# Merge stage of a hybrid decoder step: the attention, gated and state-space projections computed as three products of rounded parts and remainders, their weights loaded through one buffer

## The diff under test

The three products become three float32r products each: rounded weights by rounded input, rounded weights by the input's remainder, and the weights' remainder by rounded input, all added in PSUM. ScalarE makes the rounded parts by a copy, VectorE the remainders by a subtraction. The weights come in four chunks each through one buffer (raw); a matrix's load starts once the remainders of the one before are made. Two more PSUM banks serve the transposes, the gate of each late attention unit moves among the gelu steps, and the loads of the first eight gates, of w_out and of x move behind other waits. Cut to its core:

```diff
@@ -178,6 +178,9 @@
 AT_END = 53168
 AT_X2_END = AT_XM + TILES * D
 LOCAL = AT_END - AT_LOCAL
+
+ROUNDED = {"weights": (AT_LOCAL, 2 * 4 * D), "glu_weights": (AT_KT, 2 * 4 * D), "heads": (AT_Z4, 2 * 4 * TOK),
+           "y": (AT_XM, 2 * 4 * TOK), "glu": (AT_LOCAL + 2 * 4 * D, 2 * 4 * TOK)}
 
...
@@ -1598,17 +1601,24 @@
     sig = Region(c.arena, AT_Z4, AT_SSM).take([P, 16, TOK])
     w_out = Region(c.arena, AT_KT, AT_XM).take([P, KD, D])
     late = Region(local, 0, 3072)
-    w_glu = region.take([P, 4, D])
-    w_ssm = region.take([P, 4, D])
+    def halves(name):
+        at, size = ROUNDED[name]
+        return Region(c.rounded[name], 0, size).take([P, 2, 4, size // 8])
+
+    attn_hl = glu_w_hl = ssm_hl = None
+    attn_hl = ssm_hl = halves("weights")
+    glu_w_hl = halves("glu_weights")
+    aT_hl = halves("heads")
+    yT_hl = halves("y")
+    glu_hl = halves("glu")
+    region.pos += 8192
     c.x2 = x = Region(c.arena, AT_XM, AT_X2_END).take([P, TILES, D])
     h = late.take([P, 2, D])
     hT = late.take([P, KD, P])
-    w_attn = Region(c.arena, AT_X2_END, AT_LOCAL).take([P, 4, D])
-    glu = Region(local, region.pos, LOCAL).take([P, 4, TOK])
+    raw = Region(c.arena, AT_X2_END, AT_LOCAL).take([P, 4, D])
     y = region.take([NCH, CH, SW])
     route = Region(local, 13312, LOCAL)
     tmp = region.take([P, 2, 2, 512])
-    yT = region.take([P, 4, TOK])
     g_ffn = small.take([P, D])
     w_route = small.take([P, KD, 36])
     b_route = small.take([P, 36])
@@ -1675,15 +1685,19 @@
     earlier_ready = sem("earlier_ready")
     EARLY = 2
     LG_BANK = [4] * EARLY + [6] * (TILES - EARLY)
+    w_hi, w_lo, a_hi, a_lo, yt_lo, glu_raw, glu_hi = (
+        sem("m_w_hi"), sem("m_w_lo"), sem("a_hi"), sem("a_lo"), sem("yt_lo"), sem("glu_raw"), sem("glu_hi"))
+    raw_in = [wa_in, wg_in, ws_in]
+    weights = [attn_hl, glu_w_hl, ssm_hl]
+    YT_BANK = (4, 5, 0, 1)
+    PAIRS = ((0, 0), (0, 1), (1, 0))
     NY = GROUPS // 4
     ATTN_AFTER = [[], [0, 1, 2, 3, 4], [5, 6, 7, 8, 9], [10, 11, 12, 13, 14, 15]]
...
 
     def sync(sp):
-        sp.dma_start(w_attn[:], c.d["w_attn"]).then_inc(wa_in, 16)
+        for k in range(4):
+            sp.dma_start(raw[:, k], c.d["w_attn"][:, k]).then_inc(wa_in[k], 16)
         sp.dma_start(sig[:, 8:16], c.d["sig"][8:16].rearrange("m p t -> p m t")).then_inc(gate_a_in, 16)
-        sp.dma_start(w_glu[:], c.d["w_glu"]).then_inc(wg_in, 16)
-        sp.dma_start(w_ssm[:], c.d["w_ssm"]).then_inc(ws_in, 16)
-        sp.dma_start(sig[:, 0:8], c.d["sig"][0:8].rearrange("m p t -> p m t")).then_inc(sig_in, 16)
         sp.dma_start(g_ffn[:], c.d["g_ffn"]).then_inc(rt_in, 16)
         sp.dma_start(w_route[:], c.d["w_route"]).then_inc(rt_in, 16)
         sp.dma_start(b_route[:], c.d["b_route"]).then_inc(rt_in, 16)
@@ -1691,9 +1705,17 @@
             sp.dma_start(c.sets[s][p], c.d["w_exp"][s, p]).then_inc(c.piece_in[s][p], 16)
 
         piece(0, 0)
-        sp.wait_ge(y_ps, NY)
+        sp.wait_ge(w_lo, 4)
+        for k in range(4):
+            sp.dma_start(raw[:, k], c.d["w_glu"][:, k]).then_inc(wg_in[k], 16)
+        sp.wait_ge(w_lo, 8)
+        for k in range(4):
+            sp.dma_start(raw[:, k], c.d["w_ssm"][:, k]).then_inc(ws_in[k], 16)
+        sp.wait_ge(attn_ps, 16)
+        sp.dma_start(sig[:, 0:8], c.d["sig"][0:8].rearrange("m p t -> p m t")).then_inc(sig_in, 16)
+        sp.wait_ge(w_lo, 12)
+        sp.wait_ge(glu_ps, 16)
         sp.dma_start(w_out[:], c.d["w_out"]).then_inc(wo_in, 16)
-        sp.wait_ge(attn_ps, 16)
         sp.dma_start(x[:, 0:4], c.d["x"][0:SEQ].rearrange("(i p) d -> p i d", p=P)).then_inc(x_in, 16)
         sp.dma_start(x[0:64, 4], c.d["x"][SEQ:TOK]).then_inc(x_in, 16)
         piece(0, 1)
...
@@ -1714,6 +1736,12 @@
         sp.wait_ge(m_ready, 1)
         piece(2, 4)
 
+    def yt_turned(n):
+        return c.ps[:, YT_BANK[n % 4], 0:4 * NCH].rearrange("p (t k) -> p t k", t=4)
+
+    def yt_part(n, part):
+        return yT_hl[:, part, n // 2].rearrange("p (k t) -> p t k", t=CH)[:, 4 * (n % 2):4 * (n % 2) + 4]
+
     def gpsimd(pool):
         pool.wait_ge(y_ps, NY)
@@ -1731,16 +1759,23 @@
                                     bounds_check=TOK - 1, oob_is_err=False).then_inc(c.rows_in[q], 16)
 
     def tensor(pe):
+        def product(out, w, col, moving, t, ready=None):
+
+            for k in range(4):
+                if ready is not None:
+                    pe.wait_ge(w_lo, ready + k + 1)
+                for a, (s, m) in enumerate(PAIRS):
+                    mm = pe.matmul(out, w[:, s, k, col * P:(col + 1) * P], moving[:, m, k, t],
+                                   start=k == 0 and a == 0, stop=k == 3 and a == 2)
+            return mm
+
         def attn_unit(u):
             m, t = u // 2, slice(u % 2 * HALF, (u % 2 + 1) * HALF)
             if u == 0:
-                pe.wait_ge(wa_in, 16)
+                pe.wait_ge(a_lo, 1)
             if u >= 2:
                 pe.wait_ge(attn_done, u - 1)
-            for k in range(4):
-                mm = pe.matmul(c.ps[:, 6 + u % 2, 0:HALF], w_attn[:, k, m * P:(m + 1) * P], c.aT[:, k, t],
-                               start=k == 0, stop=k == 3)
-            mm.then_inc(attn_ps, 1)
+            product(c.ps[:, 6 + u % 2, 0:HALF], attn_hl, m, aT_hl, t, 0 if u == 0 else None).then_inc(attn_ps, 1)
 
         for pair in range(NY // 2):
             if pair >= 2:
...
@@ -1762,34 +1797,28 @@
                 attn_unit(u)
         pe.wait_ge(y_done, NY)
         for n in range(8):
-            if n >= 2:
-                pe.wait_ge(yt_out, n - 1)
+            if n >= 4:
+                pe.wait_ge(yt_lo, n - 3)
             for a in range(4):
                 t = 4 * (n % 2) + a
-                mm = pe.transpose(c.ps[:, 4 + n % 2, a * NCH:(a + 1) * NCH], y[:, t, n // 2 * P:(n // 2 + 1) * P],
+                mm = pe.transpose(c.ps[:, YT_BANK[n % 4], a * NCH:(a + 1) * NCH], y[:, t, n // 2 * P:(n // 2 + 1) * P],
                                   c.k("ident")[0:NCH, 0:NCH])
             mm.then_inc(yt_ps, 1)
         pe.wait_ge(yt_out, 8)
-        pe.wait_ge(wg_in, 16)
+        pe.wait_ge(yt_lo, 8)
         for u in range(8):
             j, t = u // 2, slice(u % 2 * HALF, (u % 2 + 1) * HALF)
             if u >= 2:
-                pe.wait_ge(glu_done, u - 1)
+                pe.wait_ge(glu_raw, u - 1)
             for e in range(2):
-                for k in range(4):
-                    mm = pe.matmul(c.ps[:, 2 * e + u % 2, 0:HALF], w_glu[:, k, (4 * e + j) * P:(4 * e + j + 1) * P],
-                                   yT[:, k, t], start=k == 0, stop=k == 3)
-                mm.then_inc(glu_ps, 1)
+                product(c.ps[:, 2 * e + u % 2, 0:HALF], glu_w_hl, 4 * e + j, yT_hl, t,
+                        4 if u == 0 and e == 0 else None).then_inc(glu_ps, 1)
         pe.wait_ge(glu_done, 8)
-        pe.wait_ge(ws_in, 16)
         for u in range(16):
             m, t = u // 2, slice(u % 2 * HALF, (u % 2 + 1) * HALF)
             if u >= 2:
                 pe.wait_ge(proj_done, u - 1)
-            for k in range(4):
-                mm = pe.matmul(c.ps[:, 4 + u % 2, 0:HALF], w_ssm[:, k, m * P:(m + 1) * P], glu[:, k, t],
-                               start=k == 0, stop=k == 3)
-            mm.then_inc(proj_ps, 1)
+            product(c.ps[:, 4 + u % 2, 0:HALF], ssm_hl, m, glu_hl, t, 8 if u == 0 else None).then_inc(proj_ps, 1)
         pe.wait_ge(proj_done, 16)
         pe.wait_ge(wo_in, 16)
         def turn(t):
@@ -1866,23 +1895,41 @@
                 act.wait_ge(y_tanh, n - 1)
             act.activation(tmp[0:NCH, n % 2, 0], c.ps[0:NCH, n % 4, :], ACT.Square).then_inc(sq_done, 1)
 
+        def split_hi(n, k):
+            act.wait_ge(raw_in[n][k], 16)
+            act.activation(weights[n][:, 0, k], raw[:, k], ACT.Copy).then_inc(w_hi, 1)
+
+        act.activation(aT_hl[:, 0], c.aT[:], ACT.Copy).then_inc(a_hi, 1)
         square(0)
         for n in range(NY):
+            if n == 1:
+                for k in range(4):
+                    split_hi(0, k)
             if n + 1 < NY:
                 square(n + 1)
             act.wait_ge(u_ready, n + 1)
             if n >= 2:
                 act.wait_ge(y_done, n - 1)
             act.activation(tmp[0:NCH, n % 2, 1], tmp[0:NCH, n % 2, 0], ACT.Tanh, scale=GELU_B).then_inc(y_tanh, 1)
+        for k in range(4):
+            split_hi(1, k)
+        act.wait_ge(attn_ps, 16)
         for n in range(8):
             act.wait_ge(yt_ps, n + 1)
-            dst = yT[:, n // 2].rearrange("p (k t) -> p t k", t=CH)[:, 4 * (n % 2):4 * (n % 2) + 4]
-            act.activation(dst, c.ps[:, 4 + n % 2, 0:4 * NCH].rearrange("p (t k) -> p t k", t=4), ACT.Copy).then_inc(yt_out, 1)
+            act.activation(yt_part(n, 0), yt_turned(n), ACT.Copy).then_inc(yt_out, 1)
+
+        def glu_rounded(u):
+            act.wait_ge(glu_raw, u + 1)
+            act.activation(glu_hl[:, 0, u // 2, u % 2 * HALF:(u % 2 + 1) * HALF], tmp[:, u % 2, 1, 0:HALF], ACT.Copy).then_inc(glu_hi, 1)
+
```

(54 more changed lines are left out.)

## The program it belongs to

```python
# end of s5_branch, y (576, 512), w_glu (512, 1024), w_ssm_proj (512, 1024)
y = jax.nn.gelu(y.reshape(bsz, t, SSM_WIDTH)).astype(u.dtype)
y_lin, y_gate = jnp.split(y @ p['w_glu'], 2, axis=-1)
out = (y_lin * jax.nn.sigmoid(y_gate)) @ p['w_ssm_proj']
# merge_and_ffn, attn_heads (576, 512), w_attn_proj (512, 1024)
attn_out = attn_heads @ p['w_attn_proj']
g_s, g_a = jnp.split(jax.nn.sigmoid(g_mrg), 2, axis=-1)
x = x + (g_s * ssm_out + g_a * attn_out) @ p['w_out']
h = rms_norm(x, p['g_ffn']).reshape(bsz * t, D_MODEL)
return x + hier_moe(h, p).reshape(bsz, t, D_MODEL)
```

## Baseline

| | us |
|---|---|
| time, median of 3 runs | 1239.16 (1238.37 to 1240.62) |
| profiled execution, its own time | 1238.19 |
| span of the profiled execution | 1236.5 |
| TensorE matmul busy | 1033.4 (84%) |
| TensorE weight load busy | 656.9 (53%) |
| VectorE busy | 411.8 (33%) |
| ScalarE busy | 328.2 (27%) |
| granted TensorE clock, mean | 0.922 |

### Profiler output for the unedited kernel

The page is one execution under the profiler, slowest core; times in us unless marked ns, Lnnn a source line. Parts: engine busy times, 40 slices in busy tenths (PEclk is TensorE's granted clock), DMA queues, the critical chain, the costliest instruction groups (busy, mean ns, idle before and its releaser), DMA issues.

```text
span 1236.5 us, 17384 instructions
## 1 busy us (share of the span) xinstructions
PE 1033.4 (84%) x6707; PEld 656.9 (53%) x6707; DVE 411.8 (33%) x928; ACT 328.2 (27%) x666; POOL 259.5 (21%) x567
## 2 busy tenths in 40 slices
PE   5999999788988777989999599988787787787770
PEld 5999999656656555767644333333333333333220
DVE  4346636746863653422313621010000000000006
ACT  6333222435752322120011113222221222122122
POOL 0004970188844310000000011111111101111110
PEclk9999999969988888979999599999989989999995
DMA  9422235242009735740330699999999999999966
GB/s 347 143 69 69 82 123 188 81 160 61 1 7 289 233 95 223 292 180 1 145 126 35 255 358 398 402 396 402 405 406 399 407 398 400 401 403 404 413 267 230
DMA packets 73455, 299.65 MB, mean 242 GB/s; under 512 B 12470, under 2 KB 32822, under 8 KB 46870
## 3 DMA queue, kind: packets, MB, share of 16 engines
q1 hardware_dynamic: 63550, 277.81, 58.2%
q0 software_dynamic: 8672, 19.69, 5.0%
q10 hardware_dynamic: 1152, 1.05, 0.3%
HBM read 284.27 MB, written 25.05 MB: 250 GB/s over the span
## 4 chain that ended last, share of the span: by engine, by line
DMA 29%; PE 24%; DVE 3%; issue 2%; SPq 2%; ACT 1%; POOL 0%; POOLq 0%; DVEq 0%
DMA local_tail<-in_w_exp 14%; DMA arena<-in_w_exp 12%; PE ps L2247 6%; PE ps L1820 4%; PE ps L1780 3%; PE ps L1790 3%; PE ps L2264 2%; PE ps L1741 2%; DMA arena<-scratch_sig 1%; SPq L2156 1%; SPq L2161 1%; PE ps L2234 1%; DVE arena L2406 1%; PE ps L1810 1%; PE ps L1831 1%
## 5 line engine op out<-in xcount | busy, mean ns | idle before, releaser
L353 PE MATMUL ps<-local_project 128*128 128x288 f32 (+4 forms) x1608 | 207.2, 291 | 15.4 <-DVE local_project L491 11.6
L2247 PE MATMUL ps<-arena,local_tail 128*64 128x512 f32 x760 | 197.1, 608 | 26.0 <-DMA arena<-in_w_exp 19.0
L353 PEld LDWEIGHTS ps<-local_project 128*128 128x128 f32 (+1 forms) x1608 | 205.9, 185 | 16.4 <-DVE local_project L392 11.6
L2349 DVE SCALAR_TENSOR_TENSOR local_tail<-arena,ps 64x512 f32<-64x512 f32 x32 | 21.7, 679 | 422.3 <-ACT arena L2315 422.3
L2247 PEld LDWEIGHTS ps<-arena,local_tail 128*64 128x64 f32 x760 | 63.8, 139 | 131.9 <-issue 130.2
L2264 PE MATMUL ps<-arena 128*64 128x512 f32 x256 | 88.0, 676 | 31.4 <-DMA arena<-in_w_exp 14.9
L2192 POOL DMA_INDIRECT scratch_rows<-local_tail,arena x32 | 29.5, 922 | 387.9 <-ACT local_tail L2323 386.8
L2264 PE MATMUL ps<-local_tail,arena 128*64 128x512 f32 x256 | 88.2, 677 | 14.9 <-DMA local_tail<-in_w_exp 14.9
L2247 PE MATMUL ps<-local_tail 128*64 128x512 f32 x264 | 80.1, 596 | 7.1 <-DMA local_tail<-in_w_exp 6.0
L2323 ACT ACTIVATE local_tail<-ps 64x512 f32<-64x512 f32 x64 | 37.9, 592 | 145.2 <-PE ps L2264 144.4
L2264 PEld LDWEIGHTS ps<-arena 128*64 128x64 f32 x256 | 26.3, 153 | 75.1 <-issue 71.8
(11 more groups left out here) (408 smaller groups left out, 1536.6 us busy)
## 6 DMA issues: line engine op xcount, KB each, us to landing
arena<-in_w_exp SPq DMA_DIRECT2D x127, 1024.0 KB, 29.1
local_tail<-in_w_exp SPq DMA_DIRECT2D x65, 1024.0 KB, 29.3
arena<-in_w_rest SPq DMA_DIRECT2D x9, 1024.0 KB, 5.7
arena<-in_w_wide SPq DMA_DIRECT2D x6, 1040.0 KB, 5.0
local_attention<-in_cache SPq DMA_DIRECT2D x40, 128.0 KB, 3.1
arena<-scratch_sig SPq DMA_DIRECT2D x2, 2304.0 KB, 14.7
arena<-in_x SPq DMA_DIRECT2D x2, 2048.0 KB, 11.7
arena<-in_cache SPq DMA_DIRECT2D x32, 128.0 KB, 3.0
```

The costliest lines, as they stand in the source:

```text
L353: mm = pe.matmul(out, stationary(s, k), moving(m, k), start=k == 0 and a == 0, stop=k == KD - 1 and a == 2)
L2247: mm = pe.matmul(c.ps[SLOTS * u:SLOTS * (u + 1), BANKS[q][u], :], XT[:, 4 * half + k], c.sets[s][2 * half + u][:, k], start=half == 0 and ...
```

## Timing with the edit

Run time went down by 1.1%.

The kernel after takes 1223.64 us (median of 4 runs, 1221.74 to 1229.06) against 1238.76 us before in the same comparison: a ratio of 0.9885, 95% interval 0.9862 to 0.9907, or 15.1 us less. The profiled execution took 1221.74 us, its span is 1219.9 us, and the mean granted clock is 0.918.

A forecast was written before the change was run, and what follows sets the result against it. TensorE was taken to bound the merge, with everything behind moving forward equally. Attention net 4, gates about 3.5, transposes 0.5, gated product 5.7 less about 1, and state-space product 5.7 gave together 18 us less: 1221 us, range 1216 to 1228.

The forecast's parts named there:

- A product costs 0.133 us in float32r and 0.489 us in float32, so each of the three saves 5.7 us: Merge projections: three float32r matmuls cost 0.400 us against 0.489 in float32, so one product falls from 31.3 to 25.6 us.
- The attention units save 5.7 us and lose 1.5 at their start: Attention units: save 5.7 us, lose about 1.5 as TensorE waits for rounded weights and the first gate; net 4.
- The late gates no longer hold up the transposes: 3.5 us: Between last gate and first transpose: 3.7 us passed before; doing these steps earlier saves about 3.5.
- The transposes save 0.5 us: Transposes: more banks stay in flight, but rounding and remainder follow each; 0.5 us saved.
- The gated product saves 5.7 us, and 1 us is lost behind it: Gated product: saves 5.7 us, gives about 1 back as rounding and remainder follow its last unit; still starts at half clock.
- The state-space product saves 5.7 us: State-space product, the last of the three in the merge: saves 5.7 us.
- The rival, half clock through both products and 1267 us: Gated and state-space products: rounding work holds the clock at 0.50, 51 us, about 1267 us; slower by over 0.2%: 0.04.
- The splits of the weights hide: Weight chunks: splitting one costs ScalarE 1.06 us and hides under units of 1.6 and 3.2 us.

## Review

### Why the prediction was right, and where terms of it missed

The prediction was 1221 us (1216 to 1228), 18 us less than before. Measured: 1223.64 us, 15.1 us less, ratio 0.9885 (0.9862 to 0.9907). **The main cause is shown: TensorE sets the pace of the merge, and two of its three projections became shorter by 6.9 and 4.1 us because three float32r passes cost less than one float32 matmul, which net of all its rounding is worth 7.9 us of the merge; the other large part is the new order of gates and gelu steps with two more banks, worth 6.3 us of the merge by itself.** With that order and those banks alone in the kernel before, the time was 1229.74 us; the three float32r products with all their rounding take it from there to 1223.64, and the merge from 124.4 to 116.5 us. In the other direction, the old order of gates put back into the kernel after made its merge 5.7 us longer, the state-space product put back to float32 2.9, and the attention product put back 1.6. The gated product was not put back alone, so its 6.9 us rest on the timelines. Together with smaller losses the merge became 14.2 us shorter, from 130.7 to 116.5 us counted from the load of w_attn to the first output matmul. All that came behind moved forward with it, and nothing was given back there: from the first output matmul to the end it took 629.6 us before and 626.6 after. The forecast of 18 us was still too large. Its terms add up to 18.4, of which attention gave 2.9 less than forecast, the transposes 1.7 less and the state-space product 1.6 less, while the gated product gave 1.2 more and the gates 0.8 more. That misses of 6.2 us were offset by 2.0 us, which kept the time near the middle of the range, is luck; that all three products became cheaper, and that the gates left the chain, is not.

Point by point:

- *A product costs 0.133 us in float32r and 0.489 us in float32, so each of the three saves 5.7 us.* Right in price: undisturbed, the state-space product took 25.7 us for 192 matmuls, 0.134 us each, against 31.3 us in float32. With it alone put back to float32, the merge was 2.9 us longer: 4.1 from the product, less 1.0 of the gap ahead of it and 0.2 elsewhere (1229.45 us in all; the other 2.9 us of the difference in the times lie outside the merge and are not explained). The Trainium skill, "FP8 and Floating Point Precision", section "TensorE Precision Notes", says that true FP32 takes four passes through the array and that the reduced-precision form reads FP32 cut to about 22 bits. Whether float32r is that form no run here shows. The times fit: one float32 matmul costs 3.65 of the float32r ones (0.489 to 0.134 us), so that three of them in its place gain 18%.
- *The attention units save 5.7 us and lose 1.5 at their start.* The loss was mis-sized. The step from the load of w_attn to the first transpose fell by 5.4 us, of which the new order alone gives 4.3 (56.3 to 51.9 us), so float32r added 1.1 of its 5.7: 4.6 us were lost, not 1.5, and nothing measured stood behind the 1.5. The first unit went chunk by chunk from 488.67 us, with waits of 0.31 to 0.47 us for each remainder, 1.7 us in all, and behind it the granted clock was 0.57 over 3 us, half speed (1.2 instead of 2.4 GHz) for most of them, which by estimate costs 1.3 us. With the attention product alone put back to float32, TensorE was busy at full clock throughout the units, and the merge was only 1.6 us longer.
- *The late gates no longer hold up the transposes: 3.5 us.* Right: VectorE no longer does gates 10 to 15 together ahead of the last two gelu steps, and the wait of 3.7 us ahead of the first transpose went, and came back at 3.71 us when the old order of gates was put back alone; that kernel took 1229.74 us, its merge 5.7 us longer. The new order and banks alone gave 4.3 us ahead of the transposes, of which 0.5 is a wait behind the load of the gates that only the profile of before shows.
- *The transposes save 0.5 us.* This step failed: they took 7.8 us instead of 6.6. More banks alone bring them to 4.9 us, and the remainders then cost 2.9. The forecast counted the copy and the subtraction behind each group, but not VectorE's queue: it still had a gate and two remainders of w_glu (1.2 us each) to do as the transposes began, was busy for 7.58 of the 7.60 us, and let TensorE stand for 2.48 us. With y's remainders ahead of the last two of w_glu, the stretch was 6.1 us and the wait 0.81.
- *The gated product saves 5.7 us, and 1 us is lost behind it.* It saved 6.9, since less of it ran at half clock (5.8 us before and 3.5 after, with 0.54 granted over its first 6.3 us before and 0.61 over its first 4.6 after). The gap behind it grew from 1.3 to 2.3 us, which is the 1 us forecast.
- *The state-space product saves 5.7 us.* It saved 4.1 in the profiled execution: 1.3 us into it the granted clock fell to 0.50 for 3.4 us. That isn't a property of the gap ahead of it alone: two kernels with the same gap of 2.3 us showed full clock and 25.7 us, as did one with the gap filled by matmuls, while another with the gap showed 27.2 again. What decides it stays open. It is worth 1.5 us.
- *The rival, half clock through both products and 1267 us,* did not happen: half clock held for the first 3.5 us of the gated product and for that stretch, and both products ran at full clock otherwise.
- *The splits of the weights hide.* Those of w_ssm did: the gated product took 27.2 us with them and without them. Those of w_attn and w_glu did not: TensorE waited for w_attn's remainders at the start of the attention units, and w_glu's kept VectorE from the transposes.

The sum of the terms as measured: 5.4 ahead of the transposes, less 1.2 in them, 6.9, less 1.0, and 4.1, which is 14.2. The remaining 1 us of the difference in the times lies within the scatter: the unchanged stretch from the output projection to the end took 626.6 to 631.1 us in the eight profiles.

### What to carry to other kernels

Price a change of number format by a matmul of the same shape that the kernel already runs, and then look at what feeds the first and follows the last matmul of each stage: the price of a matmul was right to 0.001 us, and the two largest misses, 2.9 and 1.7 us, were in good part operands being prepared on an engine that already had a queue. Where a helper engine prepares operands in program order, place the preparation that is needed first ahead of the one that is needed chunk by chunk: with y's remainders moved ahead of two of w_glu's, that stretch fell from 7.8 to 6.1 us, though the time as a whole (1221.89 us) doesn't tell it from the scatter. And when one change bundles a new format with a new order of work, run the order alone: here it held 6.3 of 14.2 us.

### What the runs showed of the hardware

- A 128x288 float32r matmul costs 0.133 to 0.134 us in a stream of them, a float32 one 0.489 us. The Trainium skill, "TensorE: Matmul & The Clock Gate", section "Back-to-back issue gap", gives N/2.4 + 2.5 ns for an isolated gap at full clock, which for 288 columns is an estimate of 122.5 ns. Four of those are 490 ns, which the float32 runs match; the float32r stream is 11 ns above one of them, and the measurement decides.
- The granted clock fell to 0.50 in a stretch in which TensorE was busy from end to end, more than 1 us after the matmuls had resumed from an idle time of 2.3 us, in two of the four profiles that have this gap unfilled and float32r on both sides of it (the kernel after, and the one with attention in float32). No such fall showed in the three profiles with a gap of 1.3 us, but the product behind it was float32 in all three, so they don't show that the length of the gap is the reason.
